# Second feed-forward block of an encoder trunk: block sums kept in PSUM, operand splits at new places, reloads in a new order

## The diff under test

In the quads of the second block VectorE writes the sums of result blocks into PSUM banks whose contents are no longer needed (`tt(ps(b), ps(c), u3_, ...)`), and scales or multiplies from there into the activation, half a row at a time; row 1 of a gate thus makes two instructions of 512 columns in place of one of 1024. The seven `split_hi` of a round stand at other places in ScalarE's program, and their `split_lo` and sums in VectorE's: about one after every second block product, where several used to follow each other. The seventh weight operand is written over the buffer S3 instead of A12 and its sum stands ahead of the low part of the sixth. In the down projection the reload of a group's seven operands is cut in two, with the first weights of the group between. One wait of TensorE, ahead of the plain round, is for the gated row 1 instead of the sum that it was made from. The hunks left out take the hooks `between` and `behind` from the helpers that the first layer still uses.

```diff
--- before.py
+++ after.py
@@ -683,11 +683,14 @@
                             sp.wait_ge(s_gsp[1], 16 * 31)
                             for stored in s_xl[0:GOPS]:
                                 sp.wait_ge(stored, 64)
-                        for j in range(GOPS):
+                        for j in (B11, T1, T4):
                             operand(q, j)
                         for e in range(4 * q, 4 * q + 4):
                             sp.wait_ge(s_wrd, U_DOWN + 2 * (e - 1))
                             weights(e)
+                            if e == 4 * q:
+                                for j in (T2, B21, B22, T3):
+                                    operand(q, j)
 
                 for b in (1, 0):
                     fetch_chunk(U_FF[l] + 4 * (1 - b), w_1[l], P * b)
@@ -905,10 +908,11 @@
                         po.wait_ge(s_wrd, n + 2)
                         sum_of(r[A11], r[A11], r[A21], ALU.subtract, s + 3)
                         lo(o + 4, 0, r[A11])
+                        po.wait_ge(s_xr[r[A12]], 16 * (LOADS[r[A12]] + loads_of(r[A12], k)))
+                        po.wait_ge(s_wrd, n + 3)
+                        sum_of(r[S3], r[A12], r[S3], ALU.subtract, s + 4)
                         lo(o + 5, 0, r[A12])
-                        po.wait_ge(s_wrd, n + 6)
-                        sum_of(r[A12], r[A12], r[S3], ALU.subtract, s + 4)
-                        lo(o + 6, 0, r[A12])
+                        lo(o + 6, 0, r[S3])
                     for d in range(4):
                         lo(7 * QUADS + 1 + d, 0, PLAIN[d])
                     for e in range(DUNITS):
@@ -1316,7 +1320,7 @@
                         pe.wait_ge(s_silu, k0 + 2 * FIT)
                         pe.wait_ge(s_u3, tb + QUADS)
                     elif m == 1:
-                        pe.wait_ge(s_c21, tb + QUADS)
+                        pe.wait_ge(s_gm, mb + ROWS_MADE - 1)
                     else:
                         pe.wait_ge(s_ha, hb + m - 1)
 
@@ -1938,7 +1942,7 @@
                             act.wait_ge(s_xr[r[A12]], 16 * (LOADS[r[A12]] + loads_of(r[A12], k)))
                         elif j == 7:
                             summed(sums + 4 * k + 4)
-                        hi(us, o, r[(A22, A11, S3, A22, A11, A12, A12)[j - 1]])
+                        hi(us, o, r[(A22, A11, S3, A22, A11, A12, S3)[j - 1]])
 
                     def plain(d):
                         act.wait_ge(s_xr[PLAIN[d]], 16 * (LOADS[PLAIN[d]] + loads_of(PLAIN[d], QUADS - 1) + 1))
@@ -1984,11 +1988,11 @@
                         k, p, t = 2 * (r - 1), r - 1, ats[r % 2]
                         final_round = r == FIT - 1
                         up(k, 3)
+                        if r > 1:
+                            split_hi(p - 1, 6)
+                        up(k, 4)
                         if r == 1:
                             act.wait_ge(s_tl, 8)
-                        else:
-                            split_hi(p - 1, 6)
-                        up(k, 4)
                         if not final_round:
                             split_hi(p, 0)
                         if r > 1:
@@ -1996,46 +2000,47 @@
                         up(k, 5)
                         first_copy(k)
                         if final_round:
+                            up(k, 6)
                             plain_hi(1)
-                            up(k, 6)
+                            up(k, 7)
                             plain_hi(0)
-                            up(k, 7)
+                            up(k + 1, 1)
                         else:
-                            split_hi(p, 1)
                             spill(p, 0)
                             up(k, 6)
+                            split_hi(p, 1)
+                            up(k, 7)
                             spill(p, 1)
+                            up(k + 1, 1)
                             split_hi(p, 2)
-                            up(k, 7)
                         k += 1
-                        up(k, 1)
                         up(k, 2)
-                        gate(tb + 2 * r - 1, 1, t)
+                        gate(tb + 3 * r - 1, 1, t)
+                        if not final_round:
+                            spill(p, 2)
                         up(k, 3)
                         if not final_round:
-                            spill(p, 2)
-                        gate(tb + 2 * r, 0, t)
+                            split_hi(p, 3)
+                        gate(tb + 3 * r, 0, t)
                         up(k, 4)
+                        if not final_round:
+                            spill(p, 3)
+                        up(k, 5)
+                        first_copy(k)
                         if final_round:
-                            up(k, 5)
-                            first_copy(k)
                             up(k, 6)
                             up(k, 7)
                             plain(0)
                             plain(1)
                         else:
-                            split_hi(p, 3)
-                            up(k, 5)
-                            first_copy(k)
-                            spill(p, 3)
+                            split_hi(p, 4)
                             up(k, 6)
-                            split_hi(p, 4)
+                            spill(p, 4)
                             up(k, 7)
                             split_hi(p, 5)
-                            spill(p, 4)
                             up(k + 1, 1)
+                            spill(p, 5)
                             up(k + 1, 2)
-                            spill(p, 5)
                     act.wait_ge(s_un, U_PLAIN)
                     split_hi(last, 0)
                     plain(2)
...
@@ -2645,53 +2645,89 @@
 
                 def phased():
                     last = len(SPLIT_ROUNDS) - 1
+                    def two_products(k):
+                        dve.wait_ge(s_un, us + 7 * k + 3)
+                        dve.wait_ge(s_snap, tb + k + 1)
+                        tt(u2_, ps(QBANK[1][k % 2][1]), s1_, ALU.add, s_u2)
+
+                    def row1_sums(k):
+                        a, b, c, d = QBANK[1][k % 2]
+                        dve.wait_ge(s_un, us + 7 * k + 5)
+                        tt(u3_, ps(b), s1_, ALU.add, s_u3)
+                        dve.wait_ge(s_u3, tb + k + 1)
+                        tt(ps(b), ps(c), u3_, ALU.add, s_c22)
+                        tt(ps(d), u3_, ps(d), ALU.subtract, s_c21)
+
+                    def row0_sum(k):
+                        c = QBANK[1][k % 2][2]
+                        dve.wait_ge(s_un, us + 7 * k + 7)
+                        dve.wait_ge(s_u2, tb + k + 1)
+                        tt(ps(c), ps(c), u2_, ALU.add, s_c12)
+                        dve.wait_ge(s_c12, tb + k + 1)
+
                     for r in range(1, FIT):
                         k, p, t = 2 * (r - 1), r - 1, ats[r % 2]
                         plain_round = r == FIT - 1
-
-                        def between_gate():
-                            if not plain_round:
-                                split_lo(p, 1)
-                                operand_sum(p, 1)
-
-                        def between_gated():
-                            if plain_round:
-                                g_lo(0, gs_before(last) - ROWS_MADE, 0, ats[PLAIN_AT % 2])
-                            else:
-                                operand_sum(p, 2)
-                                split_lo(p, 4)
-
-                        def behind_row():
-                            if not plain_round:
-                                split_lo(p, 5)
-                                operand_sum(p, 3)
-
-                        if r > 1:
-                            split_lo(p - 1, 6)
+                        a, b, c, d = QBANK[1][0]
                         if not plain_round:
                             split_lo(p, 0)
                             operand_sum(p, 0)
-                        gate_quad(us + 7 * k, 0, tb + k + 1, t, between_gate)
+                        two_products(k)
                         if not plain_round:
-                            split_lo(p, 2)
-                        gate_row(1, 2 * r + 1, t)
-                        gate_row(0, 2 * r + 2, t)
+                            split_lo(p, 1)
+                            operand_sum(p, 1)
+                        row1_sums(k)
+                        dve.wait_ge(s_c22, tb + k + 1)
+                        tt(t[:, 1, right], ps(b), rstd[:, right], ALU.mult, s_ar)
+                        dve.wait_ge(s_c21, tb + k + 1)
+                        tt(t[:, 1, left], ps(d), rstd[:, left], ALU.mult, s_ar)
                         if plain_round:
                             g_lo(1, gs_before(last) - ROWS_MADE - 1, 0, ats[PLAIN_AT % 2])
                         else:
+                            split_lo(p, 2)
+                        dve.wait_ge(s_un, us + 7 * k + 6)
+                        tt(t[:, 0, left], ps(a), rstd[:, left], ALU.mult, s_c11)
```

(48 more changed lines are left out.)

## The computation

```python
D_MODEL, SEQ, DEPTH, N_META = 1024, 1024, 2, 16
FFN_HIDDEN = 2816

def rmsnorm(x, g):
    return x * lax.rsqrt(jnp.mean(x * x, axis=-1, keepdims=True) + 1e-6) * g

def swiglu(h, w1, w3, w2):
    return (jax.nn.silu(h @ w1) * (h @ w3)) @ w2

def reference(...):
    h = jnp.concatenate([meta, x], axis=1)
    for i in range(DEPTH):
        u = rmsnorm(h, norm_mix[i])
        mix = neighbourhood_attention(u, ...) if i == 0 else gqa_attention(u, ...)
        h = h + mix
        h = h + swiglu(rmsnorm(h, norm_ffn[i]), ffn_w1[i], ffn_w3[i], ffn_w2[i])
    return rmsnorm(h, norm_final)[:, N_META:]
```

## The kernel as it stood

| | |
|---|---|
| median of three runs | 2732.88 us (2732.68 to 2734.39) |
| profiled execution, its own time | 2730.89 us |
| its span in the profile | 2729.1 us |
| busy over the span: PE / DVE / ACT / POOL | 97% / 60% / 36% / 61% |
| busy in 2200 to 2300 us (five of the quads): PE / DVE / ACT / POOL | 93.39 / 82.24 / 36.44 / 81.56 us |
| busy in 2500 to 2600 us (down projection): PE / DVE / POOL | 100.00 / 55.70 / 71.95 us |
| ScalarE, 2060 to 2440 us, `gls` waiting for the store of `gls` | 41.2 us in 16 waits, longest 5.3 |
| GpSimd, 2060 to 2440 us, `wl` waiting for ScalarE's `wh` | 64.6 us in 55 waits, longest 3.6 |
| VectorE, 2060 to 2440 us, waiting for PE | 41.6 us in 28 waits |
| granted TensorE clock, the whole span | 0.993 |

### Its profile

The page is one execution under the profiler, slowest core; times in us unless marked ns, Lnnn a source line. Parts: engine busy times, 40 slices in busy tenths (PEclk is TensorE's granted clock), DMA queues, the critical chain, the costliest instruction groups (busy, mean ns, idle before and its releaser), DMA issues.

```text
span 2729.1 us, 39028 instructions
## 1 busy us (share of the span) xinstructions
PE 2655.9 (97%) x14503; PEld 2181.2 (80%) x14503; DVE 1641.6 (60%) x2133; ACT 972.3 (36%) x1680; POOL 1673.5 (61%) x1371
## 2 busy tenths in 40 slices
PE   8999999999999999999999999999999999999997
PEld 7888888799999999999877545554777777777886
DVE  4544444447444444445877876676467888776555
ACT  4333433424222222223331556655233333332114
POOL 5655655546555555557344667665458888787664
PEclk9999999999999999999999999999999999999999
DMA  8212222512111111111333000001213433336562
GB/s 227 65 58 61 61 63 63 201 47 63 50 49 46 46 46 46 47 52 52 110 82 61 17 1 16 16 1 62 98 47 106 145 135 135 140 131 253 225 270 77
DMA packets 215615, 236.82 MB, mean 87 GB/s; under 512 B 21496, under 2 KB 183712, under 8 KB 210992
## 3 DMA queue, kind: packets, MB, share of 16 engines
q1 hardware_dynamic: 198768, 176.53, 21.0%
q10 hardware_dynamic: 16704, 58.39, 5.3%
HBM read 168.40 MB, written 61.21 MB: 84 GB/s over the span
## 4 chain that ended last, share of the span: by engine, by line
PE 73%; DVE 8%; POOL 7%; DMA 7%; issue 3%; SPq 1%; ACT 1%; ACTq 0%; POOLq 0%; DVEq 0%
PE PS L1212 20%; PE PS L1141 12%; PE PS L1465 9%; PE PS L1269 9%; PE PS L1743 6%; PE PS L1757 5%; DMA down_raw<-in_ffn_w 3%; DMA g_operands<-gls 3%; PE PS L1517 2%; PE PS L1553 2%; PE PS L1683 2%; PE PS L1493 2%; POOL wl L863 2%; POOL down_lo L931 2%; PE PS L1346 1%
## 5 line engine op out<-in xcount | busy, mean ns | idle before, releaser
L837 POOL TENSOR_TENSOR wh<-wraw,ones 128x512 fp32r<-128x512 f32 x120 | 143.6, 1197 | 369.1 <-PE PS L1141 187.3
L2396 ACT ACTIVATE pf<-PS 128x512 f32<-128x512 f32 (+1 forms) x288 | 169.9, 594 | 161.8 <-PE PS L1743 160.5
L3093 DVE TENSOR_REDUCE nmx<-PS 128x1 fp32r<-128x1044 f32 x128 | 156.8, 1228 | 102.0 <-PE PS L1683 102.0
L840 POOL TENSOR_TENSOR wl<-wraw,wh 128x512 fp32r<-128x512 f32 x120 | 189.9, 1582 | 9.4
L2530 DVE TENSOR_TENSOR h<-PS,h 128x1044 f32<-128x1044 f32 (+1 forms) x96 | 119.3, 1242 | 110.7 <-PE PS L1269 110.7
L1212 PE MATMUL PS<-uh,wh 128*128 128x512 f32 (+1 forms) x400 | 156.8, 392 | 27.0 <-POOL wl L863 26.8
L863 POOL TENSOR_TENSOR wl<-upraw,wh 128x512 fp32r<-128x512 f32 x81 | 106.4, 1313 | 122.0 <-ACT wh L1879 122.0
L1082 POOL TENSOR_TENSOR accp<-accp,pf 128x1024 f32<-128x1024 f32 x64 | 152.7, 2386 | 18.0 <-ACT pf L2396 17.0
L2259 ACT ACTIVATE pt<-PS 128x512 f32<-128x512 f32 x128 | 75.8, 592 | 233.5 <-PE PS L1517 226.9
L2530 DVE TENSOR_TENSOR h<-h,PS 128x512 f32<-128x512 f32 x160 | 108.0, 686 | 81.4 <-PE PS L1346 79.5
L1757 PE MATMUL PS<-pf,vg 128*64 128x512 f32 x576 | 155.2, 618 | 0.0
(11 more groups left out here) (387 smaller groups left out, 7875.2 us busy)
## 6 DMA issues: line engine op xcount, KB each, us to landing
g_operands<-gls ACTq DMA_DIRECT2D x63, 512.0 KB, 2.6
wraw<-in_ffn_w SPq DMA_DIRECT2D x91, 256.0 KB, 2.9
even_group<-g_operands SPq DMA_DIRECT2D x21, 1024.0 KB, 12.2
upraw<-in_ffn_w SPq DMA_DIRECT2D x83, 256.0 KB, 3.0
odd_group<-g_operands SPq DMA_DIRECT2D x14, 1024.0 KB, 13.3
wraw<-in_a_w_qkv SPq DMA_DIRECT2D x48, 256.0 KB, 2.9
down_raw<-in_ffn_w SPq DMA_DIRECT2D x40, 256.0 KB, 6.8
biasb<-bias_shifts SPq DMA_DIRECT2D x128, 72.0 KB, 2.6
```

The lines of the kernel that those rows point to most:

```text
L840: nc.gpsimd.tensor_tensor(wl[:, slot, 0:w], wraw[:, slot, 0:w], wh[:, slot, 0:w].bitcast(F32), ALU.subtract).then_inc(s_wrd, 1)
L2396: nc.scalar.activation(pf[q, s % PB, e, :], PS[q, 6 + e, :], ACT.Exp).then_inc(s_gex, 1)
L3093: nc.vector.tensor_reduce(nmx[:, i:i + 1], PS[:, set_:set_ + 3, 0:CW], AX.XY, ALU.max, negate=True).then_inc(s_mr, 1)
```

## Measured

The edit saved 1.3% of the run time.

The kernel takes 2697.98 us (median of four runs, 2693.29 to 2700.04) against 2733.52 us before (2732.68 to 2734.39 in four): a ratio of 0.9868, 95% interval 0.985 to 0.9885, or 35.5 us less. The quads lie in 2056.2 to 2479.9 us of the span before, and in 2054.0 to 2445.1 after.

The account below looks back on a forecast made before the run. The prediction took TensorE to set the quads' pace, held up by 25.9 us of waits for GpSimd's low part of the weights. Less some 4 us remaining, 22 us off 2732.9 gave 2711 us, range 2705 to 2726.

Parts of the forecast that it names:

- store waits hold up the weights: In the quads, two stores in a row (3.84 and 3.96 us) delay ScalarE's next split and the weights queued behind it.
- VectorE's savings: Gate's first row falls to 1.4 us, each gated-half product to 0.7; not on TensorE's path by itself, only room for splits.
- The sum of 25.9 us less 4: TensorE's 25.9 us of waits for the weights' low part in the quads, less some 4 that remain: 22 us off.
- The remainder: Some 4 us of waits that stay: the start of the stage, and splits standing ahead of a sum on VectorE.
- The forecast's round of 41.3 us: Round read from the quads' chain of waits, holding 38.6 us of TensorE's work; to fall to between 38.6 and 39.2 us.
- The down projection: Adds at most the 1.8 us that it waits for its own low parts.
- The way to a slower kernel: VectorE's `split_lo` and operand sums delay products 5 and 7: 1.5 us per quad, about 2741 us; slower by over 0.2%: 0.07.

## Afterwards

### Why the prediction had the sign and half of the mechanism right, and the size wrong

The forecast was 2711 us, 22 us less, within 2705 to 2726; the kernel took 2698 us, 35.5 less. The main cause of the outcome: a round of two quads can't be shorter than the longest closed loop of waits in it, a chain that leads from one round's work through other engines back to the same point of the next round. The kernel before had two such loops that were longer than the round's matmuls, 38.3 us for 168 of them at one in 0.228 us. One, 41.4 us in a round of the trace, ran through two stores that ScalarE waited for; the other, seen at 40.9 us once these two stores were left out, ran through a third operand's low part and GpSimd. The new order of splits and stores takes both to about that floor: with the new order but all block sums still in SBUF, the kernel took 2700.3 us (ratio 0.9861) and a round 38.70 us, with TensorE busy for 300 of 300 us. Which of the new places counts for how much isn't shown: in the old order, leaving out two stores and moving a third brought a round only to 39.87 us.

- **That store waits hold up the weights was right, but it was half of it.** The forecast put the whole of TensorE's waiting down to two stores in a row. With these two stores left out, their operands reloaded from another's place and the order kept, ScalarE waited for no store, and the kernel took 2722.6 us: 12 of the 35 us. A round then fell from 41.88 to 40.92 us only, because the second loop stood right behind. Moving the third operand's store behind silu and the next weights in ScalarE's program took a further 1.05 us a round when the two stores were gone, and 0.03 when they were there (2730.1 us).
- **That VectorE's savings don't lie on TensorE's path was wrong.** The forecast called them room, and worth nothing by themselves. With the block sums in PSUM and every split in its old place the kernel took 2706.4 us, 28 us less; with them in the w3 quads alone, 2708.4 us. The first loop has 12.7 us of VectorE in a w3 quad ahead of the stores: there the chain runs through VectorE before it reaches a DMA, and the forecast read only the piece with the DMA. In the second loop the sums in PSUM change how long the same instructions take, and it falls from 40.90 to 39.21 us with the sums in the w3 quads. The gains of order and sums, 34 and 28 us alone, don't add, because both take from the same 3.6 us that a round had above its matmuls (41.88 against 38.3): the sums alone leave a round of 39.06 us, the order alone 38.70, both together 38.45.
- **The sum of 25.9 us less 4 was mis-sized, and this is the step that put the time outside the range.** The forecast took the 25.9 us that TensorE waits for the weights' low part as all that the quads can give. They gave 32.7 us, 10.8 more than the sum; another 2.4 us came from the down units, which the sum left out. The 25.9 us were the listed waits of TensorE, idle time counted from a modelled end of the last matmul; the next matmul after a stop takes 0.50 us against 0.39, and the overlap of 0.16 us with the next is lost as well. From start to start, against a pitch of 0.228 us, the quads before had 27 gaps of over 0.5 us, 30.5 us beyond the pitch, and 64 gaps of 0.26 to 0.5 us, 8.5 us more that mostly no wait row names; after, 2 gaps with 4.1 us and 13 with 2.5. The remainder was sized at 4 us, and the one wait kept at the start of the stage is 3.6 us. The forecast's round of 41.3 us was one of the shorter ones; rounds 2 to 9 took 41.88 us on average before, and 38.45 after, just under the lower end of 38.6 to 39.2 us that it gave. The Trainium skill, Perfetto Trace Analysis, Identifying the Most-Contended Engine, warns that the matmul's busy share is a poor measure of headroom because pipelined instructions look smaller in the trace, and names MFU (the share of peak arithmetic) and the weight loads' busy share instead; the trace agrees: in 2200 to 2300 us PE went from 93.39 to 100.00 us busy, a factor of 1.07, but PEld from 73.83 to 81.96 us, of 1.11, and the matmuls from 400 to 439, of 1.10.
- **The down projection was nearly right in size.** It was to give at most 1.8 us; its units went from 196.9 to 194.5 us, 2.4 less, and measured 194.5 in both other traces with the interleaved reloads and 197.2 or more in the six others without. No run has the reloads alone.
- **The way to a slower kernel didn't come.** Low parts and sums of 1.7 us ahead of the sums that TensorE needs were priced at up to 1.5 us a quad. After the change TensorE's one listed wait in the quads is for the first weights.
- The weight sum ahead of the sixth low part is worth nothing that can be seen: with it put back the kernel took 2693.8 us (ratio 0.9853).

### What to carry to other kernels

Where a stage repeats, follow the chain of waits until it closes on itself, add up the whole loop, and compare it with the work of the engine that should bound it: a cut in the longest loop counts down to the next loop or to that floor, whichever comes first (here 7.9 us of stores taken out of a loop of 41.4 us gave 1 us a round, as the next loop was 40.9). A wait row names only the last piece, so test a suspected wait by taking out exactly the instruction that is waited for (here two stores at the wrong place in the round gave 0.9992, the right two 0.9966), and expect a second loop close behind, whose length the cut itself can change (40.9 us with the stores out, 39.2 with block sums in PSUM). Size the stops of TensorE by the count of matmuls or weight loads in a window, before and at full pace, not by the listed idle time.

### What the runs showed of the hardware that wasn't expected

In 2060 to 2440 us of the kernel before, VectorE's 107 two-input instructions of 512 columns with one operand in PSUM take 0.67 to 0.69 us each, whether GpSimd works beside them or not, and the 133 with both in SBUF between 0.68 and 1.81 us. From VectorE's instructions in the kernel before, 2225 to 2267 us (start, length, engine):

```profile
2235.27 1.77 DVE L2530 TENSOR_TENSOR gls<-at,gls 128x512 fp32r<-128x512 f32 x1
2236.97 0.68 DVE L2530 TENSOR_TENSOR at<-at 128x512 f32<-128x512 f32 x1
2237.76 0.69 DVE L2530 TENSOR_TENSOR ssq<-PS,ssq 128x512 f32<-128x512 f32 x1
2239.98 0.69 DVE L2530 TENSOR_TENSOR gls<-at,gls 128x512 fp32r<-128x512 f32 x1 [1.53 <-ACT gls L1961]
```

From GpSimd's in the same stretch:

```profile
2234.76 1.74 POOL L857 TENSOR_TENSOR upraw_b<-upraw_b 128x512 f32<-128x512 f32 x1
2237.31 1.50 POOL L863 TENSOR_TENSOR wl<-upraw_b,wh 128x512 fp32r<-128x512 f32 x1 [0.81 <-ACT wh L1879]
2240.54 1.29 POOL L863 TENSOR_TENSOR wl<-wraw,wh 128x512 fp32r<-128x512 f32 x1 [1.74 <-ACT wh L1879]
```

The low part of an operand (`gls<-at,gls`) takes VectorE 1.77 us beside a sum of GpSimd, and 0.69 where GpSimd is idle but for the last 0.13 us. The Trainium skill, SBUF — State Buffer, SBUF: two separate sides, says that a VectorE instruction with two SBUF inputs and a GpSimd instruction exclude each other from a shared pair of ports for a whole instruction; these rows agree, and GpSimd pays as well. When the third operand's store was moved, VectorE's low part of 1.71 us and 0.33 us of ScalarE's queue left the second loop; but GpSimd's low part and sum, which then ran beside VectorE's multiplications of 1024 columns, took 2.30 and 2.24 us in place of 1.81 and 1.72. So the move gave 1.05 us of 2.04 a round: taking an instruction out of a loop can lengthen another in it. It goes the other way too. VectorE's scaling of row 0 in that loop took 1.70 us where it started 0.14 us after a low part of GpSimd (two stores left out), and 0.69 us where it started 0.11 us before one (block sums of the w3 quads in PSUM); there the whole loop took 39.21 us in place of 40.90.
